# Moving loads, weight splits and token sums in the order of four engines in a transformer step

**Profiler page.** The page is one execution under the profiler, slowest core; times in us unless marked ns, Lnnn a source line. Parts: engine busy times, 40 slices in busy tenths (PEclk is TensorE's granted clock), DMA queues, the critical chain, the costliest instruction groups (busy, mean ns, idle before and its releaser), DMA issues.

```text
span 2483.6 us, 36209 instructions
## 1 busy us (share of the span) xinstructions
PE 2386.2 (96%) x14148; PEld 1325.0 (53%) x14148; DVE 1457.5 (59%) x1928; ACT 1040.1 (42%) x1629; POOL 880.6 (35%) x1032
## 2 busy tenths in 40 slices
PE   5999999999999889999999999999999999999998
PEld 3655555444444444555555554456666544788733
DVE  5757664888888888677888873324333211533214
ACT  2622332899999892235555542002222100233200
POOL 2300000677777672335476768001111520111100
PEclk8999999999999999999999999999999999999999
DMA  7215897233332113132665666734444446476554
GB/s 259 96 52 191 306 330 224 100 86 103 88 102 69 26 58 139 68 119 92 205 209 192 221 227 242 262 132 149 161 146 135 136 135 199 158 229 190 185 167 166
DMA packets 210148, 394.58 MB, mean 159 GB/s; under 512 B 30093, under 2 KB 142029, under 8 KB 201402
## 3 DMA queue, kind: packets, MB, share of 16 engines
q1 hardware_dynamic: 192986, 330.40, 40.3%
q10 hardware_dynamic: 16992, 61.87, 8.0%
HBM read 301.92 MB, written 90.30 MB: 158 GB/s over the span
## 4 chain that ended last, share of the span: by engine, by line
PE 66%; DVE 8%; ACT 8%; POOL 8%; DMA 5%; issue 5%; SPq 0%; ACTq 0%; POOLq 0%; DVEq 0%
PE ps L2766 22%; PE ps L2805 16%; PE ps L2356 9%; PE ps L2631 6%; DMA dn_dram<-work 3%; PE ps L2522 3%; PE ps L2506 2%; DVE work L1886 2%; POOL work L1035 2%; PE ps L2483 2%; ACT work L1262 2%; ACT ps L1273 2%; ACT work L1320 1%; POOL work L1010 1%; ACT work L1385 1%
## 5 line engine op out<-in xcount | busy, mean ns | idle before, releaser
L2766 PE MATMUL ps<-hidden_t,work 128*128 128x384 f16 (+1 forms) x4608 | 666.6, 307 | 6.6 <-issue 4.0
L2766 PEld LDWEIGHTS ps<-hidden_t,work 128*128 128x128 f16 x4608 | 449.6, 98 | 222.8 <-issue 10.1
L2805 PE MATMUL ps<-work 128*128 128x512 f16 x2244 | 473.4, 380 | 7.9 <-DVE work L2179 4.0
L2805 PEld LDWEIGHTS ps<-work 128*128 128x128 f16 x2244 | 206.3, 98 | 273.6 <-issue 28.1
L963 POOL TENSOR_TENSOR work<-work 128x512 f32<-128x512 f32 (+2 forms) x320 | 306.6, 962 | 122.6 <-DVE work L1886 68.2
L2356 PE MATMUL ps<-hidden_t,work 128*128 128x416 f16 (+2 forms) x1920 | 347.8, 339 | 1.4 <-DVE work L1742 0.6
L1035 POOL TENSOR_TENSOR work<-work 128x384 f16<-128x384 f32 (+1 forms) x116 | 117.8, 1022 | 506.8 <-ACT work L1474 506.8
L2356 PEld LDWEIGHTS ps<-hidden_t,work 128*128 128x128 f16 x1920 | 187.7, 98 | 148.9 <-issue 6.3
L1886 DVE TENSOR_TENSOR_SCAN work<-ps,work 128x512 f32<-128x512 f32 x192 | 237.2, 1270 | 18.5 <-ACT ps L1273 14.5
L910 POOL TENSOR_TENSOR work<-work,col 128x1 f32<-128x1 f32 x68 | 32.4, 476 | 498.8 <-DVE work L1630 498.7
L2196 DVE TENSOR_TENSOR work<-ps,work 128x1024 f32<-128x1024 f32 (+1 forms) x17 | 20.8, 1224 | 311.4 <-PE ps L2805 310.4
(11 more groups left out here) (268 smaller groups left out, 2886.0 us busy)
## 6 DMA issues: line engine op xcount, KB each, us to landing
work<-dn_dram ACTq DMA_DIRECT2D x96, 512.0 KB, 3.6
work<-gs_dram SPq DMA_DIRECT2D x88, 512.0 KB, 4.2
work<-gs_dram SPq DMA_DIRECT2D x44, 768.0 KB, 4.3
work<-in_w_gu SPq DMA_DIRECT2D x22, 1024.0 KB, 6.2
work<-in_w_gu SPq DMA_DIRECT2D x44, 512.0 KB, 5.0
gs_dram<-work SPq DMA_DIRECT2D x22, 1024.0 KB, 6.9
gs_dram<-work SPq DMA_DIRECT2D x66, 256.0 KB, 5.0
work<-in_w_ada SPq DMA_DIRECT2D x16, 1024.0 KB, 5.0
```

What stands on the lines that cost most here:

```text
L2766: mm = pe.matmul(ps[:, bank, 0:n], w, x, start=(q in (1, 2, 5) and k == 0 and (wh, xh) == (0, 0)), stop=(k == 3 and (wh, xh) == TERMS[-1]) ...
L2805: mm = pe.matmul(ps[r:r + rows, 2 * slot + half, :], E_HID[:, j, xh, at:at + rows], E_DHL[slab_home(g)][:, wh, 512 * half:512 * (half + 1) ...
```

**Timings so far.**

| what | value |
|---|---|
| median of 3 runs | 2485.29 us (2484.52 to 2486.0) |
| profiled execution: own time, span | 2485.29 us, 2483.6 us |
| TensorE (PE) busy | 2386.2 us, 96% of the span |
| VectorE (DVE), ScalarE (ACT), GpSimd (POOL) busy | 1457.5, 1040.1, 880.6 us |
| PE busy from 210 to 300 us (projection) | 89.89 of 90 us |
| PE busy from 930 to 950 us (end of attention) | 19.38 of 20 us |
| PE busy from 1462 to 1560 us (first w_down pass) | 92.04 of 98 us |
| stores to dn_dram: number, size, median from issue to landing | 22, 512 KB, 4.3 us |

**Reference program.**

```python
h = (layer_norm(x) * (1.0 + sc1) + sh1)
proj = h @ w_in                                   # 1024 -> 2048: pooling input u, then q, k, v
mixed = concat([pool(u), stick_breaking(q, k, v)])  # 8 heads of 64
x = layer_norm(ALPHA * x + g1 * (mixed @ w_o), ln1_g, ln1_b)
h = (layer_norm(x) * (1.0 + sc2) + sh2)
gu = h @ w_gu                                     # 1024 -> 2 x 2816
ff = (silu(gu[..., :D_FF]) * gu[..., D_FF:]) @ w_down
x = layer_norm(ALPHA * x + g2 * ff, ln2_g, ln2_b)
```

**Change tried.** Five pieces of order change; no instruction is added or removed. SyncE's queue issues the x1 loads and the ln2 rows ahead of all stores of w_down slabs, where it issued them behind the second and the sixth. ScalarE splits the weights of the next projection chunk ahead of the first block's evacuation (chunks 4 to 7) or ahead of the second's (chunks 8 to 15). ScalarE and VectorE take the first set of token sums in slab 1, behind its first hidden block, and no longer in slab 0. VectorE makes each low split of w_o one step earlier in its attention loop.

```diff
--- before.py
+++ after.py
@@ -845,18 +845,16 @@
                         x1_in(n0 + c - 8)
                 first, second = PASSES[2 * grp], PASSES[2 * grp + 1]
                 if grp == 0:
+                    sp.wait_ge(gu_mm, MM_AT[1])
+                    for n in range(3):
+                        x1_in(n)
+                    sp.wait_ge(hid_lo, HID_AT[1])
+                    sp.dma_start(ln2_rows[:, 0, :], ln2_g[0:1, :].partition_broadcast(P)).then_inc(ln_in, 16)
+                    sp.dma_start(ln2_rows[:, 1, :], ln2_b[0:1, :].partition_broadcast(P)).then_inc(ln_in, 16)
                     for g in range(NF):
                         sp.wait_ge(wd_lo, g + 1)
                         sp.wait_ge(gs_stored, ALL_STORED + 16 * g)
                         sp.dma_start(dn_dram[g], E_DHL[slab_home(g)]).then_inc(gs_stored, 16)
-                        if g == 1:
-                            sp.wait_ge(gu_mm, MM_AT[1])
-                            for n in range(3):
-                                x1_in(n)
-                        if g == 5:
-                            sp.wait_ge(hid_lo, HID_AT[1])
-                            sp.dma_start(ln2_rows[:, 0, :], ln2_g[0:1, :].partition_broadcast(P)).then_inc(ln_in, 16)
-                            sp.dma_start(ln2_rows[:, 1, :], ln2_b[0:1, :].partition_broadcast(P)).then_inc(ln_in, 16)
                 else:
                     for l, q, j in ((0, 3, NF - 2), (1, 3, NF - 2), (2, 3, NF - 2), (3, 3, NF - 2),
                                     (4, 6, NF - 1), (5, 7, NF - 1), (6, 3, NF - 1)):
@@ -1232,12 +1230,11 @@
 
             for c in range(4, 8):
                 u = c % 2
+                w_split(c + 1)
                 if c >= 6:
                     act.wait_ge(q_stored[u], 32)
                 for blk in range(5):
                     evac(c, u, B_QT[u], blk)
-                    if blk == 2:
-                        w_split(c + 1)
                     if c == 4 and 1 <= blk < 4:
                         wpool_evac(2, 2 * blk - 2, min(2 * blk, 5))
                     if c == 5 and blk >= 2:
@@ -1289,9 +1286,9 @@
                 evac(c, s, B_VT[s], 0)
                 if c > 8:
                     rows_out(m - 2)
-                evac(c, s, B_VT[s], 1)
                 if c < 15:
                     w_split(c + 1)
+                evac(c, s, B_VT[s], 1)
                 if c > 8:
                     rows_out(m - 1)
                 evac(c, s, B_VT[s], 2)
@@ -1529,14 +1526,13 @@
                     sum_split(0, 0)
                     act.activation(E_MINUS, ident[:, :], ACT.Identity, scale=-1.0).then_inc(s_hi, 1)
                 else:
-                    if j == 2:
-                        token_high(2)
+                    if j in (1, 2):
+                        token_high(2 * j - 2)
                     sum_split(j + 1, 0)
                 hidden(0, j, 1)
                 if j == 0:
                     sum_split(0, 1)
                     sum_split(1, 0)
-                    token_high(0)
                     sum_split(1, 1)
                 else:
                     if j == 1:
@@ -1991,8 +1987,8 @@
                 h, at = m // (4 * NU), m % (4 * NU)
                 if h < NH and h % 2 == 0 and 23 <= at < 33 and at % 2 == 1:
                     pool_low(h // 2, (at - 23) // 2)
-                if NTILE - 1 <= m < NTILE + 7:
-                    wo_low(m - NTILE + 1)
+                if NTILE - 2 <= m < NTILE + 6:
+                    wo_low(m - NTILE + 2)
                 if m == 224:
                     fin_maxima()
                 if m == FIN_SPREAD + 8:
@@ -2225,8 +2221,8 @@
                         if j:
                             gu_low(j + 1, (j + 1) % 2)
                         hidden(0, j, 0)
-                        if j == 2:
-                            token_low(2)
+                        if j in (1, 2):
+                            token_low(2 * j - 2)
                         sum_low(j + 1 if j else 0, 0)
                         hidden(0, j, 1)
                         if j == 1:
@@ -2236,7 +2232,6 @@
                             token_low(3)
                         if j == 0:
                             sum_low(1, 0)
-                            token_low(0)
                             sum_low(1, 1)
                             for s in range(3):
                                 own.done(v.memset(E_STAT[s], 1.0))
```

**Estimate beforehand.** The prediction took TensorE to bound the kernel, busy for 2386.2 of 2483.6 us, so only its pauses count. Its terms, 1.5 + 2 - 1.3 = +2.2 us and a little more for loads, gave 2488 us, range 2482.5 to 2495.

**After the run.** The changed kernel takes 2503.15 us (median of four runs, 2501.54 to 2503.77) against 2484.9 us for the kernel before: 18.2 us slower. The instructions are the same 36209; the profiled execution has a span of 2504.2 us, 20.6 us more than the one of before.

What follows compares the result with a forecast made beforehand.

Steps and rivals of the forecast that it cites:

- Moving the weight splits gives nothing, since TensorE is busy 89.89 of 90 us there: Projection, from 210 us on: TensorE is busy 89.89 of 90 us, so moving the weight splits there gives nothing.
- The first low split of w_o delays the last scan; 2 us: End of attention: VectorE waits for ScalarE's high split, splits, then scans; TensorE's copy comes later; cost about 2 us.
- The pause of 1.30 us in the first gate/up group goes: Start of first gate/up group: ScalarE no longer waits for token sums, so TensorE's 1.30 us pause at 1185.65 us goes.
- The store chain ends 1.5 us later: First w_down pass: first store lands near 1489 us, 21 more at 4.25 us; chain ends about 1.5 us later, TensorE follows.
- The sum: Whole kernel: 1.5 + 2 - 1.3 = +2.2 us, and a little more for loads, giving 2488 us, within 0.2%.
- a margin: First w_down loads: a little more time, unsized, because the moved loads now meet them.
- The way to the other side: Loads leave the store chain, giving back about 4 us; last scan hides its delay; about 2480 us; faster given 0.13.

**Why the prediction was wrong.**

The forecast was 2488 us in a range of 2482.5 to 2495, no change within 0.2%; the measured time is 2503.15 us, above the range. The main cause is the one that the forecast priced at nothing: ScalarE's weight splits in the projection, moved ahead of evacuations (its copies of finished products out of the buffers that TensorE writes) although the scale that VectorE computes for the split was not there yet. Moved alone they made the kernel 7.5 us slower (2492.17 against 2484.65 us), the largest of the four parts; with the low splits of w_o alone it was 5.2 us, with the token sums alone 4.2 us, with the queue's order alone 3.4 us. The four make 20.3 us, about the 18.2 us measured together.

- **"Moving the weight splits gives nothing, since TensorE is busy 89.89 of 90 us there": wrong, and the costliest step.** A busy TensorE shows that nothing can be gained there; it does not show that nothing can be lost. The profile before held the warning: ScalarE's splits waited 5.87, 5.28, 6.60 and 3.92 us for VectorE's scale in chunks 5, 8, 9 and 10. In chunk 5 that already cost TensorE a pause of 2.44 us, which ended at 208.64 us, just ahead of the 90 us that the forecast looked at:

```profile
206.78 1.15 ACT L1174 ACTIVATE work<-work,col 128x1024 f16<-128x1024 f32 x1 [5.87 <-DVE col L1737]
...
208.64 1.96 PE L2422 MATMUL ps<-work 128*128 128x512 f32 x4 [2.44 <-ACT work L1197]
```

In the other three it was harmless as long as the evacuations that TensorE needed stood ahead. Moved, the split in chunk 5 waited 16.49 us with the evacuations behind it, and TensorE paused there 3.93 us, and 3.95 us in chunk 8, where it had not paused. Moving only the splits of those four chunks cost 7.2 us (2492.73 against 2485.54 us); moving those of chunks 4, 6, 7 and 11 to 14 cost 0.8 us, with an interval that holds no change. So neither a split ahead of an evacuation nor its wait costs as such: in that kernel the moved split of chunk 7 waited 10.90 us, and TensorE did not pause. It costs where TensorE needs an evacuation before the scale is there: in chunk 5 the pooling product does, in chunk 8 the transposed rows. The Trainium skill (PSUM — Partial Sum Buffer, section Engine vs sequencer instructions) calls the queues of ScalarE, VectorE and GpSimd strict FIFO; the trace agrees, with 16.49 us of an idle ScalarE in front of evacuations whose matmuls were done.
- **"The first low split of w_o delays the last scan; 2 us": right in the mechanism, too small.** VectorE waited 1.18 us for ScalarE, split, and scanned afterwards; TensorE's pause grew from 0.28 to 3.20 us. The attention stage came out 4.6 us longer in the changed kernel. What the forecast left out is the clock: from 941.4 to 947 us, right behind the pause, the granted clock was 0.50, that is 1.2 instead of 2.4 GHz. With the low splits of w_o moved alone, the profile had the same pause with the clock at 1.00 behind it, and the way from the matmuls ahead of the pause to the first product with w_o took 2.3 us longer than before, close to the 2 us forecast; in the changed kernel it took 5.0 us longer.
- **"The pause of 1.30 us in the first gate/up group goes": it went, but the reason was wrong and a larger pause came.** ScalarE had not been held up by the token sums: it made them between two splits that waited for GpSimd's weight sums, so they were free. (The split of weights that comes next also needs a store to gs_dram, which in the changed kernel landed within 0.03 us of the split's start; which of the two held it is not separated, but the token sums did not.) Taken out of there, they left the sigmoid where it was: it came 7.11 us after TensorE had begun the second block of slab 1 before (1180.90 against 1173.79 us) and 7.14 us after it in the changed kernel (1194.17 against 1187.03 us). The token sums now stood behind a split of 2 us, the sigmoid and the hidden block. TensorE waited 4.93 us with the second set for the first, and behind that came the lower clock again (0.50 from 1199.9 to 1202 us). Net 4.3 us lost instead of 1.3 us gained.
- **"The store chain ends 1.5 us later": right in the mechanism, too small.** With the queue's order alone the first store landed at 1489.16 us, as estimated (about 1489 us), and TensorE followed the chain from the fifth slab on. But the second pass began 4.3 us later in that profile (1574.64 against 1570.38 us) and 3.1 us later in the changed kernel. The mis-sized term is the stores behind the first, taken at 4.25 us each. The last store that TensorE's work waited for was the 17th: from the second one's start at 1489.22 us to its start at 1555.35 us, 15 steps, they came every 4.41 us, and it landed at 1560.02 us where it had landed at 1555.77.
- **The sum.** +1.5 + 2 - 1.3 and a margin was forecast; 3.1 + 4.6 + 4.3 + 8.6 is what the two profiles show by stage. Two of four terms had the right sign. The sum counted pauses alone; in the changed kernel the granted clock fell to 0.50 behind five of them, and the rows there took about 9 us longer than the same rows at 1.00, an estimate from the two profiles.
- **The way to the other side** (the stores run unbroken, the scan hides its delay, about 2480 us): the stores did run unbroken, but behind a first store that took more than 10 us; the scan hid nothing.

**What to carry to other kernels.**

Before an instruction is moved forward on an engine that works in program order, look up in the profile when its operand is ready: until then it holds up everything that it now stands ahead of. Its idle time where it stood is only a part of that; the split of chunk 7 had waited 0.62 us and waited 10.89 us when moved. A stage in which TensorE is full can't gain but can lose, so list what TensorE needs from the engine behind the moved instruction and when. And an instruction that seems to hold an engine up may only fill a gap in which the engine waits for something else; compare what it would do next with when that becomes ready.

**What the runs showed of the hardware that was not expected.**

A pause of some us can cost more than itself. Behind pauses of 3.93, 3.95, 3.20, 4.93 and 1.98 us in the changed kernel the granted clock was 0.50 for a few us (for example from 279 to 281, 941.4 to 947 and 1199.9 to 1202 us), and 24 matmuls took 6.07 instead of 4.38 us. It is not certain to come, and the length of the pause alone does not decide it. With only the low splits of w_o moved, a pause of 3.21 us at the same place was followed by a granted clock of 1.00, and with all weight splits moved alone, one of 2.9 us too. And the pause of 2.44 us in chunk 5 of the projection, which that change to w_o leaves as it was, was followed by 1.00 in the profile of the kernel before (24 matmuls in 4.38 us) and by 0.50 in that of the kernel with w_o's splits moved (5.66 us). What decides between the two was not tried.
